# Four VectorE orders in a three-layer transformer kernel: key scalings, output remainders, two weight remainders

### What is the reference?

```python
for i in range(DEPTH):                                     # DEPTH = 2
    h = h + FFN_HALF * swiglu(rms_norm(h, g_ffn1[i]), ffn1_w_in[i], ffn1_w_out[i])
    hn = rms_norm(h, g_mix[i])
    h = h + (mla_mixer(hn, ...) if i == 0 else fox_mixer(hn, ...))   # 16 heads each
    h = h + FFN_HALF * swiglu(rms_norm(h, g_ffn2[i]), ffn2_w_in[i], ffn2_w_out[i])
    gate = jax.nn.sigmoid(rms_norm(h, g_ple[i]) @ ple_w_gate[i])
    h = h + gate * (p[i] @ ple_w_proj[i])
# mla_mixer: per head, q and k are normed over 96 features, rotated, then causal softmax attention
# fox_mixer: the same with a decay added to the logits
# then second_block(h): z = norm(h) @ w_in, pooling, dilated attention, projections, final norm
```

### What was edited?

All edits but one are orders on VectorE. In the first attention (`heads`) the sum over query squares of row tile 0 moves behind the maximum of head 4; the key scaling of tile 0 stays ahead of step 6, that of tile 1 moves behind step 7, and the quarters of weight remainders begin a step later, with two of them behind the last step. In the second attention (`odd`) the output remainder `ol` moves from the front of a step to behind its maxima and copy. In the second embedding stage one weight remainder moves from ahead of the embeddings to behind the last of them and behind the sixteen x remainders of the next norm. In both gate stages the third weight group's remainder is made in two halves, and TensorE waits for the first half ahead of feature block 4 and for the whole ahead of feature block 5. What is computed is the same.

```diff
-            def wide_stage(g0, q, ah_, al_, kts, k_first=0, x_wait=None, between=None, tiled=False):
+            def wide_stage(g0, q, ah_, al_, kts, k_first=0, x_wait=None, between=None, tiled=False,
+                           by_half=None):
...
-                        if t == 0:
+                        if t == 0 and j != by_half:
                             wait_group(g0 + j)
...
                 def gate_wait(t, k):
+
+                    if (t, k) == (0, 4):
+                        pe.wait_ge(lo_half, 2 if name == "p0" else 3)
+                    if (t, k) == (0, 5):
+                        wait_group(g + 2)
...
-                wide_stage(g, q, xh, xl, DK, 0, gate_wait, None, True)
+                wide_stage(g, q, xh, xl, DK, 0, gate_wait, None, True, 2)
...
                     if t and more == 2:
-                        split_to(done[0] + more)
+                        dve.wait_ge(hi_done, done[0] - 1)
+                        split_halves()
+                        split_to(done[0] + 1)
                     rest(name, r, t)
...
                     copy_keys(5)
-                    sum_queries(1, 0)
                     copy_turned(2)
                     outputs(1)
                     maxima(4)
+                    sum_queries(1, 0)
                     copy_turned(3)
                     outputs(2)
-                    for t in range(NT):
-                        scale_keys(1, t)
+                    scale_keys(1, 0)
...
                 if i == 6:
                     sum_queries(1, 1)
-                elif 7 <= i < 7 + 4 * (g + 14 - first):
-                    split_quarter((i - 7) % 4)
+                elif i == 7:
+                    scale_keys(1, 1)
+                elif i >= 8:
+                    split_quarter((i - 8) % 4)
+                if i == H + 2:
+                    split_quarter(3)
...
-                split_to(g + 7)
+
+                split_to(g + (6 if after == "n8" else 7))
                 embed(0, 0)
...
-                split_to(done[0] + 1)
+                split_to(g + 8)
...
             def odd(i):
 
-                if 0 <= i - 2 < PAIRS:
-                    j = i - 2
-                    dve.wait_ge(oh_done, OH["fox"] + j + 1)
-                    dve.tensor_tensor(ol[:, j, :], of(j), oh[:, j, :].bitcast(F32), ALU.subtract).then_inc(ol_done, 1)
...
                     dve.tensor_copy(pTf[:, 0, :], M[:, 2, 0:3 * P]).then_inc(m_read[2], 1)
+                if 0 <= i - 2 < PAIRS:
+                    j = i - 2
+                    dve.wait_ge(oh_done, OH["fox"] + j + 1)
+                    dve.tensor_tensor(ol[:, j, :], of(j), oh[:, j, :].bitcast(F32), ALU.subtract).then_inc(ol_done, 1)
                 part_at(2 * i + 1)
```

More of the change, by code:

```diff
@@ L2352, in matrix_out @@
                 rest(nname, r, 1)
-            first = done[0]
             begin, step = heads()
```

### Where does the old version spend its time?

The page is one execution under the profiler, slowest core; times in us unless marked ns, Lnnn a source line. Parts: engine busy times, 40 slices in busy tenths (PEclk is TensorE's granted clock), DMA queues, the critical chain, the costliest instruction groups (busy, mean ns, idle before and its releaser), DMA issues.

```text
span 1340.0 us, 17480 instructions
## 1 busy us (share of the span) xinstructions
PE 1320.4 (99%) x6482; PEld 1084.5 (81%) x6482; DVE 791.9 (59%) x1022; ACT 676.3 (50%) x956; POOL 148.5 (11%) x208
## 2 busy tenths in 40 slices
PE   9999999899999999999999999999999999999997
PEld 6888788788888887888888777888888788888886
DVE  6655448985555546655554577655554646564664
ACT  7444427755444426644535557544444546457442
POOL 2000003711000000000000330000000042110500
PEclk9999999999999999999999999999999999999999
DMA  9655545235665654566554743456564487444541
GB/s 301 214 188 188 188 153 167 94 112 182 194 188 188 220 189 151 163 188 188 188 190 133 247 165 117 136 186 187 188 220 157 158 250 251 145 152 150 186 162 32
DMA packets 148782, 236.46 MB, mean 176 GB/s; under 512 B 10087, under 2 KB 103447, under 8 KB 148208
## 3 DMA queue, kind: packets, MB, share of 16 engines
q1 hardware_dynamic: 143600, 222.26, 51.0%
q0 software_dynamic: 4736, 12.96, 3.2%
q10 hardware_dynamic: 384, 0.41, 0.1%
HBM read 233.43 MB, written 4.51 MB: 178 GB/s over the span
## 4 chain that ended last, share of the span: by engine, by line
PE 89%; DVE 5%; ACT 3%; issue 1%; DMA 0%; POOL 0%; SPq 0%; POOLq 0%; DVEq 0%; ACTq 0%
PE acc L606 20%; PE acc L608 20%; PE acc L607 20%; PE acc L639 7%; PE acc L640 7%; PE acc L643 7%; PE misc L681 5%; DVE wl L1947 1%; ACT wh L1429 1%; ACT xh L1473 1%; PE misc L1256 1%; PE misc L1275 1%; PE misc L1279 1%; DVE xl L1991 0%; DMA raw<-in_ffn_w_in_dram 0%
## 5 line engine op out<-in xcount | busy, mean ns | idle before, releaser
L1947 DVE TENSOR_TENSOR wl<-raw,wh 128x2048 fp32r<-128x2048 f32 (+2 forms) x203 | 458.7, 2267 | 271.1 <-ACT wh L1429 270.9
L1429 ACT ACTIVATE wh<-raw 128x2048 fp32r<-128x2048 f32 (+2 forms) x207 | 388.6, 1888 | 141.2 <-PE acc L643 124.7
L606 PE MATMUL acc<-wh,xh 128*128 128x512 f32 (+1 forms) x832 | 329.0, 395 | 2.5 <-DVE xl L1991 1.4
L608 PE MATMUL acc<-wh,xl 128*128 128x512 f32 (+1 forms) x832 | 323.1, 388 | 0.0
L607 PE MATMUL acc<-wl,xh 128*128 128x512 f32 (+1 forms) x832 | 322.7, 388 | 0.0
L606 PEld LDWEIGHTS acc<-wh,xh 128*128 128x128 f32 x832 | 156.3, 188 | 36.5 <-DVE wl L1940 3.9
L608 PEld LDWEIGHTS acc<-wh,xl 128*128 128x128 f32 x832 | 156.2, 188 | 32.8
L607 PEld LDWEIGHTS acc<-wl,xh 128*128 128x128 f32 x832 | 156.5, 188 | 30.0
L639 PE MATMUL acc<-wh,ah 128*128 128x512 f32 x320 | 125.7, 393 | 0.0
L640 PE MATMUL acc<-wl,ah 128*128 128x512 f32 x320 | 124.6, 389 | 0.0
L606 PE MATMUL acc<-wh,zh 128*128 128x512 f32 x272 | 108.3, 398 | 0.5 <-DVE zl L1991 0.5
(11 more groups left out here) (361 smaller groups left out, 1668.7 us busy)
## 6 DMA issues: line engine op xcount, KB each, us to landing
raw<-in_ffn_w_in_dram SPq DMA_DIRECT2D x172, 512.0 KB, 4.7
raw<-in_ffn_w_out_dram SPq DMA_DIRECT2D x88, 512.0 KB, 4.4
raw<-in_w_in_dram SPq DMA_DIRECT2D x64, 512.0 KB, 4.9
raw<-in_fox_w_in_dram SPq DMA_DIRECT2D x24, 512.0 KB, 4.6
raw<-in_ple_w_gate_dram SPq DMA_DIRECT2D x16, 512.0 KB, 4.1
raw<-in_mla_w_o_dram SPq DMA_DIRECT2D x8, 512.0 KB, 4.3
raw<-in_fox_w_o_dram SPq DMA_DIRECT2D x8, 512.0 KB, 4.6
raw<-in_w_out_dram SPq DMA_DIRECT2D x8, 512.0 KB, 4.4
```

The costliest lines, as they stand in the source:

```text
L606: pe.matmul(dst, hi, rhs_h, start=first, stop=False)
L608: return pe.matmul(dst, lo, rhs_h, start=False, stop=last)
L1429: act.activation(wh[:, s, 0:n], raw[:, s, 0:n], ACT.Copy).then_inc(hi_done, 1)
L1947: dve.tensor_tensor(wl[:, s, 0:n], raw[:, s, 0:n], wh[:, s, 0:n].bitcast(F32), ALU.subtract)\
```

### How long did it take before?

| | |
|---|---|
| median of 3 runs | 1342.51 us |
| the profiled execution's own time | 1341.76 us |
| its span | 1340.0 us |
| TensorE (PE) busy | 1320.4 us, 99% |
| VectorE (DVE) busy | 791.9 us, 59% |
| ScalarE (ACT) busy | 676.3 us, 50% |
| mean of one weight remainder (DVE, line 1947) | 2267 ns |
| TensorE clock granted | 0.999 of full |

### Faster or slower?

Run time stayed within half a per cent, up by 0.26%.

The changed kernel takes 1345.68 us (median of 14 runs, 1344.65 to 1348.95) against 1342.26 us before (14 runs, 1341.35 to 1344.26): 1.0026 times, 95% interval 1.0019 to 1.0034. It is 3.4 us slower. The profiled execution is one of the longer ones, 1348.69 us, so its losses are larger than those of the median run.

A forecast was written before the change was run, and what follows sets the result against it. The prediction took TensorE, busy 99% of the span, to set the time, so only its waits could move the end. Key scaling +1.2, late weight remainder +2.1 and removed waits -1.2 gave +2.1 us: 1344.6 us, range 1342.6 to 1346.2.

The forecast's parts named there:

- The sum: Whole kernel: 1.2 + 2.1 - 1.2 = +2.1 us, giving 1344.6 us; within 0.2% (2.7 us) at chance 0.60.
- the less likely case: Whole kernel slower, chance 0.34; strongest way: first attention's wait drags last quarters into output projection, half of 1.2 us lost: 1346.0 us.
- The second key scaling behind step 7 of the first attention: First attention: head 8's transposes wait for the scaling, 1.8 us of empty VectorE, less 0.6 us for a moved quarter: +1.2 us.
- One weight remainder behind the sixteen x remainders that follow the second embedding stage: Behind second embedding stage: remainder ends at 1073.77, TensorE stands 2.8 us, less 0.7 us of earlier start: +2.1 us.
- The third weight remainder of each gate stage in halves, and the second attention's output remainders behind its maxima: Waits of 0.5 us in two gate stages and 0.7 us in second attention come nearly all back: -1.2 us.

### Why the prediction held in its range and not in its terms

The main cause of the 3.4 us: two of the four edits each make TensorE wait for VectorE, 2.4 us in the first attention and 2.6 us behind the second embedding stage, and in or behind each of these waits TensorE's granted clock fell to its 1.2 GHz level for a while (about 10 us and about 3.4 us in the profiled execution). Alone, on top of the other two edits (1340.40 us), the key scaling brought the kernel to 1343.64 us and the late weight remainder to 1343.91 us. With products computed for nothing in both waits, so that TensorE stayed busy while the order stayed the same, the changed kernel came from 1345.68 to 1343.29 us.

- **The sum.** 1344.6 us was forecast, +2.1 us, within 0.2% as the likeliest case and slower by more with a chance of 0.34. Measured were 1345.68 us, +3.4 us or 0.26%, so the less likely case came. The range, 1342.6 to 1346.2 us, held it, in part by luck: the gains were about 0.6 us larger than forecast, which made up for a part of what the clock cost. By the starts of instructions the order alone makes 1.24 + 2.07 - 1.78 = +1.5 us; the rest is put down to the clock, which cost 2.58 and 1.38 us where it fell.
- **The second key scaling behind step 7 of the first attention (forecast +1.2 us: 1.8 us in which VectorE is empty, less 0.6 us for a quarter of a weight remainder that moves to where it has slack).** The mechanism held: head 8's transposes wait for the scaling, and transposes, scores and maximum then run in series. VectorE stood 1.58 us for them where the clock stayed high. In the profiled executions the attention took, from its first transposes to the output projection, 44.23 us before and 45.47 us with the scaling moved and the wait filled: 1.24 us by the order. That this meets the forecast is in part luck: the stand was 0.2 us shorter than forecast and what came off it 0.3 us less, though the edit also shortened an earlier wait of TensorE from 1.56 to 1.08 us, which was not priced. What the prediction put at nothing is the clock. With the wait not filled the granted clock went from 1.00 to 0.50, the next step took 4.27 us instead of 2.49, and the attention took 48.05 us, 2.58 us more; the kernel took 1343.64 us, against 1341.09 us with the wait filled.
- **One weight remainder behind the sixteen x remainders that follow the second embedding stage (forecast a wait of 2.8 us, less 0.7 us, +2.1 us).** The wait was 2.63 us and the embeddings came 0.85 us earlier, so both parts held. In the profiled executions the stretch from the first product behind the stage to the pooling took 156.87 us before and 159.79 us with the remainder late and the wait filled; less the 0.85 us that is 2.07 us by the order. With the wait not filled it took 161.17 us, 1.38 us more, since the products behind the wait ran at half the clock: six of them took 2.72 us, against 1.50 us with the wait filled. By the medians filling made the kernel 1.2 us faster, 1342.70 us against 1343.91 us.
- **The third weight remainder of each gate stage in halves, and the second attention's output remainders behind its maxima (forecast -1.2 us).** They brought 2.1 us by the medians, 1.8 us by the starts of instructions in the two profiles: 0.56 and 0.52 us in the gate stages, and 0.70 us in the second attention, as forecast there. The step that failed is the pricing of the gate stages by the 0.27 us for which TensorE was seen idle in each: twice that came back. The idle time counts from the end of the last product, but products overlap. Read from start to start before the change, the two products ahead of the wait took up 0.89 us instead of the 0.45 us of the same pair elsewhere, and the first one behind it 0.33 us instead of 0.23: 0.54 us, in the second gate stage as in the first.

```profile
509.22 0.61 PE L643 MATMUL acc<-wh,xl 128*128 128x512 f32 x2
510.11 0.50 PE L639 MATMUL acc<-wh,xh 128*128 128x512 f32 x1 [0.27 <-DVE wl L1947]
510.44 0.40 PE L640 MATMUL acc<-wl,xh 128*128 128x512 f32 x1
```

- **The failed step of the whole** is pricing a wait by its length alone. The prediction saw both waits and had them nearly right, and put at nothing what the clock does from then on: 2.58 us in the first attention and 1.38 us behind the second embedding stage.

By the medians the key scaling cost 1343.64 - 1340.40 = 3.2 us and the late remainder 1343.91 - 1340.40 = 3.5 us, and 1340.40 + 3.24 + 3.51 = 1347.2 us is 1.5 us above the changed kernel. In the profiled execution of the changed kernel the two costs did not overlap, for both stand in it whole: 4.4 us in the first attention, and 4.55 us behind the second embedding stage against 0.85 us earlier embeddings. The 1340.40 us of the kernel with both orders put back already hold some of the clock's cost: in the profiled execution of that kernel the first attention took 45.20 us, 0.97 us more than before, at an unchanged order and with stretches at 0.50. Whether that explains the 1.5 us stays open.

On the clock the Trainium skill, page "TensorE: Matmul & The Clock Gate", section "What's actually happening", says that the clock has just two levels, set by how busy TensorE has lately been. This case's rows agree: stretches read 1.00 or 0.50, with values between only where a change falls inside a stretch. In its section "HAM oscillation — how this bites in real kernels" the same page describes a kernel in which each wait for a transfer throttles the clock again, so that the products behind it start at the lower one. The 0.63 us products behind the 2.63 us wait, against 0.39 us before it, agree in the main, though there the first product still started at 1.00.

### What carries over to other kernels?

Where an in-order engine is already full, moving an operation later is not free if another engine may not go on without it: look at who waits for its semaphore, and at what that engine has to do before the first one gets work again. A remainder that is moved behind a loop must still be done before its reader comes; here the reader came 2.6 us too soon, and the start of that reader was in the trace of before. And a wait that is new on TensorE should be priced with the slower products behind it: here that added 1.2 to 1.4 us to one wait and 2.5 to 2.6 us to the other. Where such a wait can't be avoided, products computed for nothing in it can give the slower part back: nine of them gave 2.55 us here.

### What was not expected of the hardware?

The clock also fell behind waits that are well shorter than the two new ones, and not in every execution. With the key scalings and the weight remainder both put back, so that only the halves and the output remainders stayed changed, the profiled execution (1341.12 us; the fastest took 1339.46 us) shows it behind a 1.57 us wait in the first attention, which the kernel before has too. Its timeline and stretches:

```profile
265.50 0.49 PE L834 MATMUL acc<-qkT 96*128 96x128 f32 x2 [1.57 <-DVE qkT L2272]
```

```profile
266.00:267.00 1.00, 1.00 (x9) 0.86 (x8) 1.00 (x3) 1.00 (x4) 0.00 (x0) 0.84 0.00 0
267.00:268.00 1.00, 1.00 (x7) 1.00 (x6) 0.96 (x5) 0.66 (x3) 0.79 (x2) 0.50 0.00 0
268.00:270.00 2.00, 2.00 (x11) 1.81 (x11) 1.51 (x5) 2.00 (x6) 1.05 (x1) 0.50 0.03 8
```

The profiled execution of the kernel before had a 1.56 us wait at the same place and a granted clock of 1.00 throughout that attention. Two more kernels with the old order of that attention, both with the late weight remainder, differ in the same way: the one without products in the second wait kept 1.00 there and took 44.23 us for the attention, the one with them fell to 0.50 and took 45.17 us. So one and the same order can lose the clock or keep it, and where it lost it this cost about 0.95 us.

This goes with the spread of the executions, though only one execution of each kernel has a profile. The kernel with both orders put back ran from 1339.46 to 1342.18 us, with a mean granted clock of 0.998 or 0.999 in its five fastest executions and 0.995 and 0.996 in its two slowest. With the key scaling moved again and its wait filled with products it ran from 1340.88 to 1341.75 us at 0.997 to 0.999, though the order of that one is worse.
